# Softmax attention: the probabilities multiplied by the reciprocals in place, and turned by a transpose

### Which function is being tuned?

```python
# swa
sink = sinks.astype(jnp.float32).reshape(kvh, g, 1, 1)
m = jnp.maximum(jnp.max(s, axis=-1, keepdims=True), sink)
e = jnp.exp(s - m)
p = e / (jnp.sum(e, axis=-1, keepdims=True) + jnp.exp(sink - m))
o = jnp.einsum('...hgqs,...shd->...qhgd', p.astype(v.dtype), v)
...
# mla
p = jax.nn.softmax(jnp.where(vis, s, NEG_BIG), axis=-1)
return jnp.einsum('bhqk,bkc->bqhc', p.astype(ckv_all.dtype), ckv_all)
```

### Which lines change?

`invert` now also multiplies the unit's probabilities by the reciprocals, in place, on VectorE, one instruction per head (one for a sample unit), and signals `weights_ready` in the place of `id_ready`. `turn` waits for that and uses TensorE's transpose with the plain identity. GpSimd's `scale_identity` and its buffer are gone. An event `hid_ready` of the feed-forward blocks has another name and does the same.

```diff
             def invert(L, u):
                 b, n = u % 2, 1 if unit(u)[2] == 4 else 2
                 exp_wait(dve, L, u)
                 if u >= 2:
-                    dve.wait_ge(id_ready.sem, id_ready.at(L, u - 1))
+                    dve.wait_ge(weights_ready.sem, weights_ready.at(L, u - 1))
                 dve.reciprocal(m.stat[:, b, 6:6 + n], m.stat[:, b, 4:4 + n]).then_inc(recip_done.sem, 1)
+                dve.wait_ge(recip_done.sem, recip_done.at(L, u + 1))
+                nk = unit_keys(u)
+                flat = m.prob[:, b, :, :].rearrange("p a n -> p (a n)")
+                for a in range(n):
+                    prob = flat[:, 0:nk] if n == 1 else m.prob[:, b, a, 0:nk]
+                    ins = dve.tensor_scalar(prob, prob, m.stat[:, b, 6 + a:7 + a], None, ALU.mult)
+                ins.then_inc(weights_ready.sem, 1)
...
-            def scale_identity(L, u):
...
-                pool.tensor_tensor(m.scaled_id[:, b, 0:n, :], ident[:, :].unsqueeze(1).to_broadcast([P, n, P]),
-                                   m.stat[:, b, 6:6 + n].unsqueeze(2).to_broadcast([P, n, P]), ALU.mult) \
-                    .then_inc(id_ready.sem, 1)
...
             def turn(L, u):
                 v, tiles = unit(u)[2], unit_tiles(u)
-                pe.wait_ge(id_ready.sem, id_ready.at(L, u + 1))
+                pe.wait_ge(weights_ready.sem, weights_ready.at(L, u + 1))
...
-                        ins = pe.matmul(to, flat[:, P * i:P * i + kn], m.scaled_id[:, u % 2, 0, :], start=True, stop=True)
+                        ins = pe.transpose(to, flat[:, P * i:P * i + kn], ident[:, :])
                         continue
                     for a in range(2):
-                        ins = pe.matmul(ps[:, 6 + a, P * i:P * i + P], m.prob[:, u % 2, a, P * i:P * i + P],
-                                        m.scaled_id[:, u % 2, a, :], start=True, stop=True)
+                        ins = pe.transpose(ps[:, 6 + a, P * i:P * i + P], m.prob[:, u % 2, a, P * i:P * i + P],
+                                           ident[:, :])
                 ins.then_inc(turned.sem, 1)
```

More of the change, by code:

```diff
@@ L313, in arena @@
             m.probT = over(f"probT_{i}", [P, 2, 2, 512])
-            m.scaled_id = over(f"scaled_id_{i}", [P, 2, 2, P])
             m.stat = over(f"stat_{i}", [P, 2, 8])
@@ L371, in hybrid_step @@
         hidhi_ready = ev("hidhi_ready", 44)
-        hid_ready = ev("hid_ready", 44)
+        hweights_ready = ev("hweights_ready", 44)
         xhi_ready = ev("xhi_ready", 32, 8)
@@ L437, in hybrid_step @@
         recip_done = ev("recip_done", UNITS)
-        id_ready = ev("id_ready", UNITS)
+        weights_ready = ev("weights_ready", UNITS)
         turned = ev("turned", UNITS)
@@ L966, in two_pairs @@
                                               m.hid_hi[:, tile + pr + i * 2, :].bitcast(F32), ALU.subtract) \
-                               .then_inc(hid_ready.sem, 1)
+                               .then_inc(hweights_ready.sem, 1)
                     if g == 0:
@@ L1456, in _ @@
                         .then_inc(k_placed.sem, 1)
-                for u in range(UNITS):
-                    scale_identity(L, u)
                 squares(L, 1, lambda t: pool.wait_ge(drained.sem, drained.at(L, US[f"out{t}"] + 1)), "cq.norm")
@@ L1539, in ffn @@
                             ready(L, d0 + q, v0 + q, i)
-                            wait = (lambda k: pe.wait_ge(hid_ready.sem, hid_ready.at(L, j0 + k + 1))) \
+                            wait = (lambda k: pe.wait_ge(hweights_ready.sem, hweights_ready.at(L, j0 + k + 1))) \
                                 if q == 0 else None
```

### What did one profiled run look like?

One profiled execution on the slowest core, in us unless ns is written; L12 is line 12 of the kernel. 1 busy time (PEld: TensorE's weight loads), 2 busy tenths in 40 slices (PEclk: granted clock), 3 DMA queues, 4 the chain that ended last, 5 costly groups with the idle time before them and its releaser, 6 DMA issues. The chain is left out here.

```text
span 2462.1 us, 46461 instructions
## 1 busy us (share of the span) xinstructions
PE 2408.9 (98%) x19198; PEld 2341.7 (95%) x19198; DVE 1230.9 (50%) x1710; ACT 766.4 (31%) x1131; POOL 269.3 (11%) x194
## 2 busy tenths in 40 slices
PE   8999999998999999999999999999989999999997
PEld 8999999997799999999999999999967999999997
DVE  6434334787545434345754343457865453343456
ACT  4212223435533222223332121233465232221231
POOL 0000003101140000004300000040010400000043
PEclk9999999999999999999999999999999999999998
DMA  4322223211022222223223222232110222222231
GB/s 158 109 84 85 85 77 94 85 61 50 1 61 87 85 78 85 80 83 94 87 77 116 77 85 86 77 103 78 58 36 1 86 77 86 77 85 85 78 94 65
DMA packets 60284, 194.28 MB, mean 79 GB/s; under 512 B 9137, under 2 KB 13489, under 8 KB 60153
## 3 DMA queue, kind: packets, MB, share of 16 engines
q1 hardware_dynamic: 58864, 190.12, 25.1%
q10 hardware_dynamic: 1296, 2.38, 0.3%
HBM read 188.59 MB, written 3.88 MB: 78 GB/s over the span
## 5 line engine op out<-in xcount | busy, mean ns | idle before, releaser
L1493 PE MATMUL ps<-xg_hi,w_hi 128*128 128x288 f32 x3616 | 778.9, 297 | 12.5 <-DVE w_lo L870 11.1
L1493 PE MATMUL ps<-xg_lo,w_hi 128*128 128x288 f32 x3616 | 774.9, 296 | 0.0
L1493 PE MATMUL ps<-xg_hi,w_lo 128*128 128x288 f32 x3616 | 774.7, 296 | 0.0
L1493 PEld LDWEIGHTS ps<-xg_hi,w_hi 128*128 128x128 f32 x3616 | 583.1, 189 | 15.0 <-DVE w_lo L870 11.1
L1493 PEld LDWEIGHTS ps<-xg_lo,w_hi 128*128 128x128 f32 x3616 | 583.3, 189 | 0.0
L1493 PEld LDWEIGHTS ps<-xg_hi,w_lo 128*128 128x128 f32 x3616 | 583.0, 189 | 0.0
L870 DVE TENSOR_TENSOR w_lo<-w_raw,w_hi 128x1024 fp32r<-128x1024 f32 x344 | 427.6, 1244 | 235.4 <-ACT w_hi L576 229.8
L576 ACT ACTIVATE w_hi<-w_raw 128x1024 fp32r<-128x1024 f32 x344 | 360.4, 1049 | 388.6 <-PE ps L1493 388.0
L1493 PE MATMUL ps<-hid_hi,w_hi 128*128 128x288 f32 x1664 | 356.5, 296 | 0.0
L1493 PE MATMUL ps<-hid_lo,w_hi 128*128 128x288 f32 x1664 | 356.4, 296 | 0.0
L1493 PE MATMUL ps<-hid_hi,w_lo 128*128 128x288 f32 x1664 | 356.2, 296 | 0.0
(11 more groups left out here) (223 smaller groups left out, 1597.2 us busy)
## 6 DMA issues: line engine op xcount, KB each, us to landing
w_raw<-w_all SPq DMA_DIRECT2D x344, 512.0 KB, 3.6
h<-x_t ACTq DMA_DIRECT2D x8, 288.0 KB, 7.6
y_t<-y SPq DMA_DIRECT2D x16, 144.0 KB, 1.9
uq_w<-uq SPq DMA_DIRECT2D x2, 768.0 KB, 5.3
p_raw<-p_t SPq DMA_DIRECT2D x2, 576.0 KB, 6.5
ukv_w<-ukv SPq DMA_DIRECT2D x2, 384.0 KB
ckv<-ckv_c SPq DMA_DIRECT2D x2, 256.0 KB, 5.3
ckv_o<-ckv SPq DMA_DIRECT2D x2, 256.0 KB, 3.8
```

The source lines that it names most:

```text
L1493: ins = pe.matmul(ps[:, bank(u) + c, 0:HALF], w, m[:, k, c * HALF:(c + 1) * HALF], start=(k == kts[0] and i == 0), stop=(k == kts[-1] and ...
```

### How fast was the old version?

| | before |
|---|---|
| median of three runs | 2464.92 us (2464.24 to 2465.0) |
| span of the profiled execution, first to last instruction | 2462.1 us |
| TensorE busy over the span | 2408.9 us (98%) |
| VectorE / ScalarE / GpSimd busy over the span | 1230.9 / 766.4 / 269.3 us |
| attention of layer 0, first `turn` to the next dense product | 577.29 to 688.65 us |
| of it 577.29 to 681.50 us (104.21 us): TensorE / VectorE / ScalarE / GpSimd busy | 96.59 / 62.92 / 66.07 / 16.08 us |
| GpSimd `scale_identity` (L1435), 60 times | 398 to 614 ns each |

### What happened to the run time?

About level: a run takes 0.48% more time than it did.

| | before | after |
|---|---|---|
| median | 2464.58 us (2463.66 to 2465.0, 4 runs) | 2477.24 us (2474.09 to 2478.02, 4 runs) |
| ratio | | 1.0048, 95% interval 1.0036 to 1.0061: slower |
| profiled execution: span, its own time | 2462.1 us | 2475.9 us, 2477.73 us |
| mean granted TensorE clock | 0.997 | 0.986 |
| TensorE / VectorE / ScalarE / GpSimd busy | 2408.9 / 1230.9 / 766.4 / 269.3 us | 2400.7 / 1261.9 / 766.5 / 235.2 us |

A stage runs from the first `turn` to the first mla projection (swa), then from projection to projection, and the last one to the next dense product. The attention of the two layers is 14.28 us longer, and the span is 13.8 us longer: all of the difference lies there.

What follows compares the result with a forecast made beforehand. It took the loop through VectorE and ScalarE to bound swa units, TensorE the turns around mla projections. Swa 6 less 0.5, plus mla 1.5, made 7 us a layer, 14 in all: 2479 us, 2456 to 2496 us 8 times in 10.

Steps and rivals of the forecast that it cites:

- a longer loop through VectorE: Swa units: the loop maximum, two exponentials, reciprocal, next maximum, 2.13 us, sets the pace and grows by the new multiplications.
- A turn by transposes costs about half: TensorE's turns: five transposes take 0.73 us, four fp32 products 1.13 us, so 0.15 against 0.28 us each.
- The multiplications lie whole on the loop from one maximum through the exponentials to the next: Swa units of two heads, 256 keys: VectorE's multiplications, 0.35 us each, add 0.65 us with the overlap.
- About 2 us more per swa pair: Swa pairs: longer loop, partly offset by earlier copies of turned probabilities; 6 us a layer, less 0.5 for the last turn.
- In the mla pairs the loop grows beyond TensorE's slack: Mla pairs: loop grows 2.8 us over four units, about 1 us slack, turns return 1.6; about 0.5 us per pair.
- TensorE's saving in the swa units no longer counts: Swa units: the loop sets the pace, so 0.5 us of TensorE time saved per unit brings nothing.
- the 4.8 us forecast for the turns: Mla stages, per layer: shorter turns ahead of and behind the projections, bound by TensorE, give back 1.6 us per pair.
- the forecast of 7 us a layer: Attention of each layer: swa and mla terms together make it 7 us longer, 14 us in all.
- the loop's share: Attention: the claimed loss from multiplications on the VectorE loop, net of TensorE's savings, the whole 7 us a layer.

### Why was the prediction right, and where its reason failed?

The forecast was 2479 us, slower, and 2477.24 us was measured, inside the range. That the size came out is luck: the sum's reason, a longer loop through VectorE, holds only in part, and the main cause is not in it.

The main cause of the measured loss is TensorE's clock. In the change, TensorE turns the probabilities faster and has to wait longer for them, so it stands idle for up to 2.86 us at a time, where it was 1.29 us at most in attention before, and behind such gaps it was granted 1.2 GHz: the granted clock was 0.74 to 0.89 in the sliding-window stage and the last mla stage of both layers, against 1.00 in all of attention before. The work that then lies on the path took longer: the first four products of a projection 3.60 us against 2.11, the eight transposes of one of the last turns 1.94 us against 1.06 at the full clock. With unused products put into the gaps and nothing taken away, the clock was back at 0.997 and the time at 2464.56 us, 0.9999 of before [0.9990, 1.0009]; with the same waits but without the products it was 2476.88 us; with products in only two gaps a layer, 2470.84 us.

So it is shown that the loss is the half clock, and that products in the gaps prevent it. What lowered the clock is shown less closely: the kernel after has both longer gaps and transposes where products were, and in the run with products in place of the transposes the gaps were shorter too (2.13 us at most). In the two swa stages the granted clock was 0.76 and 0.74 with both parts of the change, 0.89 and 0.82 with the transposes alone, 0.95 and 0.90 with the multiplications alone, 1.00 before. Nor does the length of one gap decide: two waits of 1.64 us around the second projection left the clock at 1.00, while the swa stage of layer 0, with waits of up to 1.74 us, had 0.76.

- *A turn by transposes costs about half.* Right: four in 0.63 us against 1.13 us in the sliding-window units, both at the full clock.
- *The multiplications lie whole on the loop from one maximum through the exponentials to the next, and lengthen it by 0.65 us in units of 256 keys.* Right: 2.13 us became 2.77 us; without the multiplications it was 2.12 us, with the next maximum taken ahead of them 2.18 us. One multiplication of 256 elements took 350 ns, as estimated.
- *About 2 us more per swa pair.* Too much. With the gaps filled, at a granted clock of 1.00, the second pair took 12.43 us in place of 11.27 us from maximum to maximum: two of the five steps grew by 0.65 us and one by 0.39, but two became shorter by 0.18 and 0.34 us. In the last of these VectorE had waited 1.01 us before, for scores that stood behind a turn and a product with the values in TensorE's order. A swa stage cost 2.15 and 2.29 us more in the two layers, not 5.5.
- *In the mla pairs the loop grows beyond TensorE's slack, 1.5 us a layer in all.* Wrong in sign: at the full clock the mla stages became 1.63 us shorter in each layer (by pairs 0.3 shorter, 0.85 longer and 2.2 shorter). The terms, 2.8 us for the loop less 1 us of slack less 1.6 us from the shorter turns, leave 0.2 us per pair and not the 0.5 that went into the sum, and no row shows the slack. With the transposes and no multiplications the three stages became 5.47 us shorter in layer 0 and 4.35 us in layer 1, near the 4.8 us forecast for the turns; so it is the loop that was priced too high, at 5.4 us a layer, where the difference of the two runs leaves 3 to 4 us.
- *TensorE's saving in the swa units no longer counts.* This is the step that failed, and not only in size: making the work of an engine off the path shorter was taken to be free. It went with a lower clock, and the work done at that clock lies on the path. The prediction has no term for that; in the attention of the kernel before, the granted clock was 1.00 throughout, so its profile didn't show it there.

So the forecast of 7 us a layer came true by an error of some 6 us a layer in one direction (the loop's share, which at the full clock nets to about +0.6 us a layer: +2.2 and -1.6) and a missing term of about the same size in the other (the half clock: 13.1 us over both layers, 6.6 us each, from the 223.55 us of attention with the gaps filled to 236.65 us without).

Each part was also run by itself. With the products of before but VectorE's multiplications, the kernel took 2478.63 us (+13.9 us); with transposes and no multiplication, 2452.61 us (-12.1 us). Their sum is +1.8 us, so 10.9 us of the loss come only with both. With the gaps filled they nearly cancel. How much of the +13.9 and of the -12.1 us is itself clock (0.994 and 0.992 on the mean) was not separated.

### What carries over to other kernels?

Before a cheaper instruction on TensorE is counted as harmless at worst, look at what it will wait for: where the engine's work shrinks and its input comes later, the idle gaps grow, and the granted clock in the windows of the profile behind such gaps has to be read before a longer loop is blamed. A cheap way to tell the two apart is to put work whose result is not used into the gaps, with a twin run that keeps the waits and leaves the work out. And an in-place multiplication by a reciprocal is better placed behind the next unit's maximum in an engine's order: here it cost 0.05 us of the loop there instead of 0.65, and the kernel took 2467.69 us instead of 2477.24, though its clock stayed below that of before (0.990 against 0.997).

### What did the runs show of the hardware that was not expected?

- TensorE's granted clock fell to 0.50 behind waits of 2.86 and 2.29 us inside a kernel that is 97% busy on TensorE; with those gaps filled with products it stayed at 1.00. In the swa stages it fell to 0.50 with no wait over 1.78 us. The same stage differs between the two layers of one execution: 0.76 and 0.74, 0.84 and 0.89. The times spread more where the clock was lower on the mean: over 3.9 us in 4 runs of the kernel after and 12.1 us in 10 of the one with the maximum ahead, against 1.1 us in 10 with the gaps filled; that the clock makes the spread is not shown.
- VectorE's multiplication by a per-partition scalar took 283 ns for 128 elements, 350 ns for 256 and 483 ns for 512, which is 0.52 ns for a further element; from a multiply-add with two such scalars (579 ns for 576) 0.71 ns had been estimated.
